# Neighbourhood attention: edge strips of the image take 12 key rows instead of 15

## The chip, the cores and the metric

The kernel runs on one core of one Trainium2 chip. The metric is the device time of one launch in microseconds (us); lower is better. Engines are named as the profile names them: PE is TensorE, PEld its weight loads, ACT is ScalarE, DVE is VectorE, POOL is GpSimd, and SP is the SyncE queue that issues nearly all DMAs.

## What is computed

One encoder layer on two sequences, an image of 64 x 64 tokens and one of 16 x 64, with shared weights. After a modulated RMS norm the tokens are projected to two head groups. Group A, the part that changes here, is a 2-D neighbourhood attention with 8 heads of 64: each query at row r sees 8 key rows, beginning at `clip(r - 4, 0, rows - 8)`, and 16 key columns. The reference, cut:

```python
def row_step(args):
    r, q_r = args
    start = jnp.clip(r - kh // 2, 0, rows - kh)            # kh = 8
    k_rows = lax.dynamic_slice_in_dim(kg, start, kh, axis=2)
    v_rows = lax.dynamic_slice_in_dim(vg, start, kh, axis=2)
    k_blk = k_rows[:, :, :, k_idx]                         # 32 columns for each block of 16 queries
    v_blk = v_rows[:, :, :, k_idx]
    s = jnp.einsum('bhnqd,bhrnkd->bhnqrk', q_b, k_blk)
    bias = jnp.transpose(bias_c[:, dr], (0, 2, 3, 1, 4))   # learned, -inf outside the window
    p = softmax(s + bias over the 8 x 32 keys)
    return jnp.einsum('bhnqrk,bhrnkd->bhnqd', p, v_blk)
```

Group B is a two-directional retention; both groups meet in an output projection. All is float32.

## The kernel before

The program runs five stages one after the other: modulation, the projections of attention, those of retention with its backward scan, `attention_stage` (L971), and `out_stage` with the output projection. The first two thirds of the time are projections; `attention_stage` lasts from about 2126 to 2664 us of the span. Only this stage is changed.

**Strips, bodies, units.** Queries are taken in strips of 8 rows. A strip needs the keys of at most 15 rows, and before the change each strip loads 15 (`KR`). There are ten strips (`STRIPS`, L57): six inner ones, two at the top of the two images, two at the bottom. Two strips are one body, its halves; four heads are one group. So each of the two groups has three inner bodies, a top body and a bottom body, ten bodies in all: bodies 0 to 2 and 5 to 7 are inner, 3 and 8 top, 4 and 9 bottom. A body has 8 units, four column blocks of 16 query columns in each half. A unit is 128 queries (8 x 16) times four heads. The two outer column blocks see 24 key columns (360 keys), the two middle ones 32 (480 keys). The keys are cut into chunks of 8 columns by 15 rows, 120 keys each, three chunks in outer units and four in middle ones (`CHUNKS`, L53).

**One unit on the engines.** For each head PE multiplies the queries' high and low part with the keys (`score`, L1276: two matmuls of 360 or 480 columns); DVE adds the bias table and takes the minimum (`add_bias`, L1199); ACT makes the exponential and writes it in chunk order (`exponentiate`, L1150); PE transposes each chunk (`turn`, L1290: one matmul each); ACT (even heads) or DVE (odd heads) takes the chunks out of PSUM (`take_out`, L1164 and L1209); PE multiplies them with the values (`value`, L1299: two matmuls of 64 columns for each chunk). DVE scales the unit's output (`scale_unit`, L1216). PE's order is written out by hand in `unit` (L1313): the transposes of two heads, the scores of the next unit, then values and transposes in turns. One PSUM bank and one buffer stand behind each of the two `take_out` engines, so a value matmul waits for its `take_out`, and scores wait for the keys of the next strip (`k_in`) where a half begins.

**SP's order.** For each half, SP waits until the scores of the same half of the body before are done, then loads queries (two DMAs, L1035) and keys (one DMA, L1037); it waits until that half's values are done and loads the values (one DMA, L1043); then it waits for the outputs of the half before and stores them (L1049). SP does one thing after the other. `refill` (L1070) stands in this order too: the bias tables of inner, top and bottom strips differ, there are two table slots, and after bodies 2, 3, 4 and 7 SP copies a masked table over a slot (L1073, 2400 KB), waits for it, and issues 24 small DMAs with the biases (L1066). The next body's loads are behind it: during bodies 3, 4, 5 and 8 the loads for the first half of the following body are issued only after a refill.

**Last body.** In body 9, ACT and DVE also split the output weights into two parts, once for each unit (`make_hi` L243, `make_lo` L247, at the end of `unit`).

Of the kernel before, what the change touches and what calls it, by code (L numbers as in the profile page):

```python
# [43 lines left out]
KR, KC = 15, 32  # L44
KEYS = KR * KC
# [14 lines left out]
    + [(S_ROWS - QR, S_ROWS - KR), (S_ROWS + P_ROWS - QR, S_ROWS + P_ROWS - KR)]  # L60
# [10 lines left out]

T_CREDIT, O_CREDIT = 1, 2

# [897 lines left out]
def attention_stage(nc, qT_d, kT_d, v_d, bias_rows, ident, masked_d, w_out, na_d):  # L971
# [4 lines left out]
    with ExitStack() as ctx:  # L976
# [6 lines left out]
        v_strip = sb("v_strip", [P, 2, W // 8, GW])  # L983
# [25 lines left out]
        GROUP_KEYS = KR * 8  # L1009
# [10 lines left out]
        def _(sp):  # L1020
# [9 lines left out]
            def load_qk(b, half):  # L1030
# [21 lines left out]
            def fill(n, kinds=range(3)):  # L1052
# [3 lines left out]
                for r in range(QR):  # L1056
# [4 lines left out]
                    else:  # L1061
                        key0, dr0 = min(r - 4, 0) + KR - QR, min(r - 4, 0) - r + WIN_H - 1
# [14 lines left out]
            def body(b):  # L1077
                for half in range(2):
                    load_qk(b, half)
                    load_v(b, half)  # L1080
# [17 lines left out]
            for g in range(NH // GH):  # L1098
# [6 lines left out]
                body(b0 + INNER)  # L1105
                refill(3 * g + 2, b0 + INNER - 1)
                body(b0 + INNER + 1)
# [41 lines left out]
        def _(act):  # L1149
            def exponentiate(b, j):  # L1150
# [13 lines left out]
            def take_out(b, j):  # L1164
                act.wait_ge(probs_turned, STEPS * b + j + 1)
                at_least(act, valued, STEPS * b + j - 1)
                chunks = CHUNKS[KIND[j // GH % COLS]]
                nc.scalar.activation(probs_T[0:GROUP_KEYS, 0, 0:chunks].rearrange("p c q -> p (c q)"),
                                     t_banks[0][0:GROUP_KEYS, 0:chunks].rearrange("p c q -> p (c q)"),
                                     ACT.Copy).then_inc(turned_act, 1)  # L1170

            def unit(b, u, split=False):
                j = GH * u
                take_out(b, j)
                exponentiate(b, j + GH)
                exponentiate(b, j + GH + 1)
                take_out(b, j + 2)
                exponentiate(b, j + GH + 2)
                exponentiate(b, j + GH + 3)
                if split:  # L1180
                    w_out.make_hi(act, u)

            act.sem_inc(turned_act, T_CREDIT)
            for j in range(GH):
                exponentiate(0, j)
            for u in range(UNITS):
                unit(0, u)
            with act.Fori(1, BODIES - 1) as b:
                for u in range(UNITS):
                    unit(b, u)  # L1190
            for u in range(UNITS - 1):
                unit(BODIES - 1, u, True)
            take_out(BODIES - 1, STEPS - GH)
            take_out(BODIES - 1, STEPS - GH + 2)
# [3 lines left out]
        def _(dve):  # L1198
            def add_bias(b, slot, j):  # L1199
# [3 lines left out]
                keys = KR * WIDTH[kind]  # L1203
# [493 lines left out]
```

## Time and profile before

| | us |
|---|---|
| median of 3 runs (3209.3 to 3222.52) | 3218.47 |
| the profiled execution, its own time | 3212.37 |
| its span in the profile | 3210.5 |
| PE busy in the span | 3096.3 (96%) |
| DVE, ACT, POOL busy | 1411.8, 853.0, 463.8 |
| mean granted TensorE clock | 0.982 |

The profile shows the profiled execution. Its own time is 1.9 us more than its span. A busy PE is the union of its matmuls' times, which overlap; what one instruction costs in a full stream is read from the distance between starts, not from its duration. The granted clock is 1.00 at 2.4 GHz and 0.50 at 1.2 GHz. Times in windows and timelines count from the start of the span.

### The profile page before, as it was taken

The page shows a single profiled execution, that of the slowest core. Times are in us where ns is not written, and L with a number is a line of the kernel's source. Part 1 is how long each engine was busy: PE and PEld are TensorE (multiplying, and loading weights), DVE is VectorE, ACT ScalarE, POOL GpSimd, SP SyncE. Part 2 cuts the span into 40 slices and gives each one's busy share as a digit, 9 for nine tenths or more (in the row PEclk, how much of TensorE's full clock was granted, in tenths as well). Part 3 has the DMA queues.
Part 4 walks back from the last instruction along what each step waited for, and adds up shares of the span by engine and source line. Part 5 has one row for each costly group of instructions (what it writes and reads, how often), then busy time and mean ns, then how long its engine had stood idle before and what let it go on. Part 6 is the DMA issues. An engine that isn't in the chain of part 4 may idle for free. (4 is left out here: it accounts for less than half of the span.)

```text
span 3210.5 us, 50204 instructions
## 1 busy us (share of the span) xinstructions
PE 3096.3 (96%) x16672; PEld 2631.2 (82%) x16672; DVE 1411.8 (44%) x3183; ACT 853.0 (27%) x1832; POOL 463.8 (14%) x462
## 2 busy tenths in 40 slices
PE   5899999999998999999999999969999997999999
PEld 1788888888887888888888888859999996888887
DVE  2434343333334433333333333336665665655554
ACT  2223232323232211111111111125555562111110
POOL 0111111111111000000000000012223322222221
PEclk8999999999999999999999999989999998999999
DMA  7344544454446222222222222257788755666664
GB/s 293 121 146 140 165 139 148 138 170 137 147 141 205 75 81 81 81 81 81 81 75 75 78 78 81 81 151 205 209 248 243 217 177 174 202 202 203 204 203 142
DMA packets 218221, 473.48 MB, mean 147 GB/s; under 512 B 27092, under 2 KB 92628, under 8 KB 213078
## 3 DMA queue, kind: packets, MB, share of 16 engines
q1 hardware_dynamic: 217016, 468.66, 45.7%
q0 software_dynamic: 1152, 4.19, 0.4%
q8 instruction: 23, 0.38, 0.1%
q14 instruction: 30, 0.25, 0.0%
HBM read 301.92 MB, written 170.85 MB: 147 GB/s over the span
## 5 line engine op out<-in xcount | busy, mean ns | idle before, releaser
L299 PE MATMUL proj<-w_att_hi,a_h_hi 128*128 128x512 f32 x2560 | 1025.5, 401 | 18.1 <-DVE w_att_lo L275 10.4
L299 PE MATMUL proj<-w_att_hi,a_h_lo 128*128 128x512 f32 x2560 | 1001.9, 391 | 0.0
L299 PE MATMUL proj<-w_att_lo,a_h_hi 128*128 128x512 f32 x2560 | 1000.3, 391 | 0.0
L299 PEld LDWEIGHTS proj<-w_att_hi,a_h_hi 128*128 128x128 f32 x2560 | 483.2, 189 | 111.2 <-DVE w_att_lo L275 11.7
L299 PEld LDWEIGHTS proj<-w_att_hi,a_h_lo 128*128 128x128 f32 x2560 | 482.1, 188 | 103.7
L299 PEld LDWEIGHTS proj<-w_att_lo,a_h_hi 128*128 128x128 f32 x2560 | 483.6, 189 | 92.5
L1308 PE MATMUL o_bank<-v_strip,probs_T 120*128 120x64 f32 x2240 | 295.4, 274 | 7.3 <-DVE probs_T L1213 5.2
L1308 PEld LDWEIGHTS o_bank<-v_strip,probs_T 120*128 120x128 f32 x2240 | 284.2, 194 | 19.6 <-DVE probs_T L1213 11.7
L1603 PE MATMUL o_proj<-w_out_hi,o_m_hi 128*128 128x512 f32 x640 | 256.8, 401 | 2.5 <-DVE o_m_lo L1524 2.5
L1125 POOL CAST q_block<-q_strip 128x512 fp32r<-128x512 f32 x80 | 48.8, 610 | 1444.3 <-DMA q_strip<-qT_d 1128.9
L1603 PE MATMUL o_proj<-w_out_hi,o_m_lo 128*128 128x512 f32 x640 | 253.4, 396 | 0.0
L1603 PE MATMUL o_proj<-w_out_lo,o_m_hi 128*128 128x512 f32 x640 | 253.2, 396 | 0.0
L1158 ACT ACTIVATE probs<-biased,neg_max 128x360 f32<-128x360 f32 (+1 forms) x320 | 204.0, 638 | 122.6 <-DVE neg_max L1204 117.2
L488 POOL TENSOR_TENSOR qk_stat<-qk_stat,minus_half 128x8 f32<-128x8 f32 x80 | 131.2, 1640 | 538.2 <-DVE qk_stat L549 538.2
L820 DVE TENSOR_TENSOR weighted<-r_so,within 128x512 f32<-128x512 f32 x40 | 27.7, 692 | 399.3 <-PE r_so L906 399.3
L1213 DVE COPY probs_T<-t_bank 120x384 f32<-120x384 f32 (+1 forms) x160 | 99.8, 624 | 186.4 <-PE t_bank L1295 178.4
L1204 DVE CUSTOM_DVE_ANT_0 biased<-s_bank,bias_tables 128x360 f32<-128x360 f32 (+1 forms) x320 | 171.4, 590 | 17.5 <-PE s_bank L1286 16.7
L1286 PE MATMUL s_bank<-k_strip,q_block 128*128 128x360 f32 (+1 forms) x640 | 146.8, 373 | 22.7 <-DMA bias_tables<-bias_rows 18.7
L388 ACT ACTIVATE a_h_full<-a_h_full,a_mod_now 128x128 f32<-128x128 f32 x320 | 127.7, 482 | 149.1 <-POOL a_mod_now L374 145.7
L767 ACT ACTIVATE raw<-proj 128x512 f32<-128x512 f32 x80 | 47.6, 597 | 445.4 <-PE proj L299 445.4
L1295 PE MATMUL t_bank<-ident,probs 128*120 128x128 f32 x1120 | 165.1, 276 | 0.0
L509 ACT ACTIVATE qk_squares<-proj 128x512 f32<-128x512 f32 x80 | 47.9, 598 | 410.8 <-PE proj L299 410.8
(131 smaller groups left out, 3486.1 us busy)
## 6 DMA issues: line engine op xcount, KB each, us to landing
k_strip<-kT_d SPq DMA_DIRECT2D x20, 1920.0 KB, 11.7
a_x<-in_x SPq DMA_DIRECT2D x40, 512.0 KB, 4.5
a_xT<-in_xT SPq DMA_DIRECT2D x40, 512.0 KB, 5.1
h_d<-a_h_hi SPq DMA_DIRECT2D x40, 512.0 KB, 2.7
h_d<-a_h_lo SPq DMA_DIRECT2D x40, 512.0 KB, 3.4
kT_d<-k_parts SPq DMA_DIRECT2D x80, 256.0 KB, 4.5
q_strip<-qT_d SPq DMA_DIRECT2D x40, 512.0 KB, 7.1
o_x<-in_x SPq DMA_DIRECT2D x40, 512.0 KB, 3.9
```

What stands on the lines that cost most here:

```text
L299: last = self.nc.tensor.matmul(bank, h[:, par, k, :], w[:, k, cols], start=(k == 0 and j == 0), stop=(k == KB - 1 and j == 2))
L388: last = self.nc.scalar.activation(self.h_full[:, k * P:(k + 1) * P], self.h_full[:, k * P:(k + 1) * P], ACT.Identity, scale=self.mod_now[ ...
L488: nc.gpsimd.tensor_tensor(stat[:, 2, a, :], stat[:, 1, a, :], exps[:, 0:NH], ALU.pow).then_inc(rstd_made, 1)
L509: nc.scalar.activation(squares[:, a, :], banks[a][:], ACT.Square).then_inc(squared, 1)
L1125: nc.gpsimd.tensor_copy(hi, src).then_inc(q_placed, 1)
L1158: nc.scalar.activation(probs[:, j % 4, 0:keys].rearrange("p (c r w) -> p c r w", r=KR, w=8), biased[:, j % 4, 0:keys].rearrange("p (r c w) ...
L1204: nc.vector.tensor_tensor_reduce(out=biased[:, j % 4, 0:keys], in0=s_banks[j % 4][:, 0:keys], in1=table(slot, kind)[:, j % GH, :], scale=1 ...
L1213: nc.vector.tensor_copy(probs_T[0:GROUP_KEYS, 1, 0:chunks], t_banks[1][0:GROUP_KEYS, 0:chunks]).then_inc(turned_dve, 1)
L1286: last = nc.tensor.matmul(s_banks[h][:, 0:KR * width], q_block[:, u % 2, part, h, :], keys[:, :, k0:k0 + width], start=(part == 0), stop=( ...
L1295: last = nc.tensor.transpose(t_banks[j % 2][0:GROUP_KEYS, c, :], probs[:, j % 4, c * GROUP_KEYS:(c + 1) * GROUP_KEYS], ident[:])
L1308: last = nc.tensor.matmul(o_banks[u % 2][:, cols], probs_T[0:GROUP_KEYS, j % 2, c, :], v_strip[0:GROUP_KEYS, u // COLS, K0[u % COLS] // 8 ...
L1603: last = nc.tensor.matmul(banks[2 * par + n][:], m[:, par, k, :], w[:, k, n * 512:(n + 1) * 512], start=(k == 0 and j == 0), stop=(k == KB ...
```

## The change

Edge strips (top and bottom) use 12 key rows (`ER`): rows 0 to 11 at a top edge, the last 12 at a bottom edge. Outer column blocks there keep three chunks, now of 8 columns by 12 rows (96 keys, 288 in all). Middle blocks have 384 keys, in three chunks of 4 rows by 32 columns (128 keys each) instead of four chunks of 120. `exponentiate` writes these chunks in the order row, column in a group of 8, group; it reads its input with a step of 8 elements there. The values of the middle blocks have to lie in the same order in partitions, so `v_strip` gets 12 slots instead of 8, and the load of an edge strip's values is eight DMAs instead of one: two of 96 partitions by 3 KB and six of 128 partitions by 1 KB. Keys of an edge strip are 12 rows instead of 15. Inner strips are as before. Because edge and inner bodies now differ, PE's and ACT's loops over bodies are cut: in each group the first two inner bodies stay in a loop, the third and the two edge bodies are written out. `next_edge` tells `unit` which shape the next unit's scores have. The rest of the diff passes `edge` along in `add_bias`, `take_out` and DVE's `body`, and sets the bias tables of the bottom edge for 12 rows.

```diff
+ER = 12
...
-    + [(S_ROWS - QR, S_ROWS - KR), (S_ROWS + P_ROWS - QR, S_ROWS + P_ROWS - KR)]
+    + [(S_ROWS - QR, S_ROWS - ER), (S_ROWS + P_ROWS - QR, S_ROWS + P_ROWS - ER)]
...
+V_SLOTS = 12
+EDGE_SLOTS = [[0, 1, 2], [3, 4, 8], [9, 10, 11], [5, 6, 7]]
+INNER_V_LOADS, EDGE_V_LOADS = 16, 16 * 8
+
 T_CREDIT, O_CREDIT = 1, 2
+
+
+def strip_shape(column, edge):
+
+    kind = KIND[column]
+    if not edge:
+        chunks = CHUNKS[kind]
+        return KR, chunks, KR * 8, [K0[column] // 8 + c for c in range(chunks)]
+    if kind == 1:
+        return ER, 3, 4 * KC, EDGE_SLOTS[column]
+    return ER, CHUNKS[kind], ER * 8, EDGE_SLOTS[column]
...
-        v_strip = sb("v_strip", [P, 2, W // 8, GW])
+        v_strip = sb("v_strip", [P, 2, V_SLOTS, GW])
...
+            def load_qk(b, half, edge=False):
+                keys = (ER if edge else KR) * W
...
-                sp.dma_start(k_strip[:, half].bitcast(F32),
-                             kT_d[:, heads, bass.ds(k0 * W, KR * W)]).then_inc(k_in[half], 16)
-
-            def load_v(b, half):
+                sp.dma_start(k_strip[:, half, :, 0:keys].bitcast(F32),
+                             kT_d[:, heads, bass.ds(k0 * W, keys)]).then_inc(k_in[half], 16)
+
+            def load_v(b, half, edge=False):
                 g, q0, k0 = rows_of(b, half)
                 wait_apart(sp, valued, STEPS * b + HALF_STEPS * (half - 1))
-                sp.dma_start(v_strip[0:GROUP_KEYS, half].rearrange("p c n -> p (c n)"),
-                             v_flat[g, bass.ds(k0 * 8, GROUP_KEYS), :]).then_inc(v_in[half], 16)
+                if not edge:
+                    sp.dma_start(v_strip[0:KR * 8, half, 0:W // 8].rearrange("p c n -> p (c n)"),
+                                 v_flat[g, bass.ds(k0 * 8, KR * 8), :]).then_inc(v_in[half], 16)
+                    return
+                for c in (0, 5):
+                    sp.dma_start(v_strip[0:ER * 8, half, c:c + 3].rearrange("p c n -> p (c n)"),
+                                 v_flat[g, k0 * 8:(k0 + ER) * 8, c * GW:(c + 3) * GW]).then_inc(v_in[half], 16)
+                for column in (1, 2):
+                    c = K0[column] // 8
+                    for slot, r in zip(EDGE_SLOTS[column], range(k0, k0 + ER, 4)):
+                        sp.dma_start(v_strip[:, half, slot],
+                                     v_d[g, r:r + 4, :, c:c + 4].rearrange("r w c n -> (r w) c n")
+                                     ).then_inc(v_in[half], 16)
...
-                chunks = CHUNKS[KIND[j // GH % COLS]]
-                keys = chunks * GROUP_KEYS
-                nc.scalar.activation(probs[:, j % 4, 0:keys].rearrange("p (c r w) -> p c r w", r=KR, w=8),
-                                     biased[:, j % 4, 0:keys].rearrange("p (r c w) -> p c r w", r=KR, w=8),
-                                     ACT.Exp, scale=-1.0,
+                rows, chunks, group, _ = strip_shape(j // GH % COLS, edge)
+                turned_in, raw = probs[:, j % 4, 0:chunks * group], biased[:, j % 4, 0:chunks * group]
+                if group == 4 * KC:
+                    turned_in = turned_in.rearrange("p (x y c) -> p x y c", x=rows, y=8)
+                    raw = raw.rearrange("p (x c y) -> p x y c", x=rows, y=8)
+                else:
+                    turned_in = turned_in.rearrange("p (c x y) -> p c x y", x=rows, y=8)
+                    raw = raw.rearrange("p (x c y) -> p c x y", x=rows, y=8)
+                nc.scalar.activation(turned_in, raw, ACT.Exp, scale=-1.0,
...
+            for g in range(NH // GH):
+                b0 = g * G_BODIES
+                if g == 0:
+                    body(0, False, False)
+                with act.Fori(b0 + (g == 0), b0 + INNER - 1) as b:
+                    body(b, False, False)
+                body(b0 + INNER - 1, False, True)
+                body(b0 + INNER, True, True)
+                if g < NH // GH - 1:
+                    body(b0 + INNER + 1, True, False)
+                else:
+                    body(b0 + INNER + 1, True, False, units=UNITS - 1, split=True)
...
-                        last = nc.tensor.matmul(s_banks[h][:, 0:KR * width], q_block[:, u % 2, part, h, :],
-                                                keys[:, :, k0:k0 + width], start=(part == 0), stop=(part == 1))
+                        last = nc.tensor.matmul(s_banks[h][:, 0:rows * width], q_block[:, u % 2, part, h, :],
+                                                keys[:, 0:rows, k0:k0 + width], start=(part == 0), stop=(part == 1))
...
-                for c in range(CHUNKS[KIND[j // GH % COLS]]):
-                    last = nc.tensor.transpose(t_banks[j % 2][0:GROUP_KEYS, c, :],
-                                               probs[:, j % 4, c * GROUP_KEYS:(c + 1) * GROUP_KEYS], ident[:])
+                _, chunks, group, _ = strip_shape(j // GH % COLS, edge)
+                for c in range(chunks):
+                    last = nc.tensor.transpose(t_banks[j % 2][0:group, c, :],
+                                               probs[:, j % 4, c * group:(c + 1) * group], ident[:])
                 last.then_inc(probs_turned, 1)
...
-                    last = nc.tensor.matmul(o_banks[u % 2][:, cols], probs_T[0:GROUP_KEYS, j % 2, c, :],
-                                            v_strip[0:GROUP_KEYS, u // COLS, K0[u % COLS] // 8 + c, cols],
+                    last = nc.tensor.matmul(o_banks[u % 2][:, cols], probs_T[0:group, j % 2, c, :],
+                                            v_strip[0:group, u // COLS, slots[c], cols],
...
-            with pe.Fori(0, BODIES - 1) as b:
-                for u in range(UNITS):
-                    unit(b, u)
-            for u in range(UNITS):
-                unit(BODIES - 1, u, u == UNITS - 1)
+            score(0, 0, False)
+            for g in range(NH // GH):
+                b0 = g * G_BODIES
+
+                before = g * (INNER * INNER_V_LOADS + 2 * EDGE_V_LOADS)
+                edges = before + INNER * INNER_V_LOADS
+                with pe.Fori(b0, b0 + INNER - 1) as b:
+                    body(b, False, False, INNER_V_LOADS * (b - b0 + 1) + before)
+                body(b0 + INNER - 1, False, True, edges)
+                body(b0 + INNER, True, True, edges + EDGE_V_LOADS)
+                body(b0 + INNER + 1, True, False, edges + 2 * EDGE_V_LOADS)
```

## Rows read from the trace of the kernel before

**Rows 1.** The page: head and busy time of each engine.
```profile
span 3210.5 us, 50204 instructions
PE 3096.3 (96%) x16672; PEld 2631.2 (82%) x16672; DVE 1411.8 (44%) x3183; ACT 853.0 (27%) x1832; POOL 463.8 (14%) x462
```
**Rows 2.** Busy time by stretch, bodies 3 to 6, 9: length, engines, clock, DMA share, GB/s.
```profile
2305.30:2355.30 50.00, 49.87 (x402) 47.89 (x402) 30.73 (x96) 29.74 (x80) 15.03 (x16) 1.00 0.84 248
2355.30:2405.40 50.10, 49.97 (x403) 47.99 (x403) 30.73 (x96) 29.75 (x80) 15.01 (x16) 1.00 0.85 243
2405.40:2461.30 55.90, 52.79 (x403) 50.71 (x402) 30.96 (x96) 29.89 (x80) 17.24 (x20) 0.95 0.86 260
2461.30:2513.20 51.90, 51.77 (x401) 49.54 (x401) 30.99 (x96) 29.91 (x80) 17.14 (x20) 0.96 0.81 241
...
2613.20:2661.60 48.40, 47.83 (x384) 45.51 (x384) 36.11 (x94) 33.83 (x80) 9.40 (x10) 1.00 0.22 73
```
**Rows 3.** Timeline of PE, body 2: the first transposes of five successive units (start, length).
```profile
2255.32 0.82 PE L1295 MATMUL t_bank<-ident,probs 128*120 128x128 f32 x6
...
2261.18 1.04 PE L1295 MATMUL t_bank<-ident,probs 128*120 128x128 f32 x8
...
2268.29 1.04 PE L1295 MATMUL t_bank<-ident,probs 128*120 128x128 f32 x8
...
2274.92 0.82 PE L1295 MATMUL t_bank<-ident,probs 128*120 128x128 f32 x6
...
2280.32 0.82 PE L1295 MATMUL t_bank<-ident,probs 128*120 128x128 f32 x6
```
**Rows 4.** Timeline of SP: keys behind body 3's refill, body 4's refill and keys.
```profile
2332.65 0.61 SPq L1037 DMA_DIRECT2D k_strip<-kT_d  x1
...
2360.13 0.43 SPq L1073 DMA_DIRECT2D bias_tables<-masked_d  x1
2372.03 11.13 SPq L1066 DMA_DIRECT2D bias_tables<-bias_rows  x24
...
2384.51 0.61 SPq L1037 DMA_DIRECT2D k_strip<-kT_d  x1
```
**Rows 5.** Landing, SP's DMAs by tile: keys behind a refill, values without and with one.
```profile
DMA to landing us min/median/max: 11.4/11.4/11.4
DMA to landing us min/median/max: 7.6/7.6/7.7
DMA to landing us min/median/max: 9.1/12.3/15.5
```
**Rows 6.** Timeline of PE: scores of the next body's first unit, bodies 0, 3, 4, 5.
```profile
2200.37 1.58 PE L1286 MATMUL s_bank<-k_strip,q_block 128*128 128x360 f32 x8 [1.01 <-DMA k_strip<-kT_d]
2350.52 1.57 PE L1286 MATMUL s_bank<-k_strip,q_block 128*128 128x360 f32 x8
2400.53 1.56 PE L1286 MATMUL s_bank<-k_strip,q_block 128*128 128x360 f32 x8
2453.80 1.60 PE L1286 MATMUL s_bank<-k_strip,q_block 128*128 128x360 f32 x8 [3.01 <-DMA k_strip<-kT_d]
```
**Rows 7.** Busy time by stretch: the 10 us after the stall in body 5.
```profile
2455.20:2465.40 10.20, 10.20 (x46) 9.71 (x45) 4.25 (x14) 4.36 (x13) 1.89 (x2) 0.50 1.03 265
```
**Rows 8.** Groups by line and shape, attention stage: count, busy us, mean ns, idle before.
```profile
L1158 ACT ACTIVATE probs<-biased,neg_max 128x480 f32<-128x480 f32 x160 | 109.9, 688 | 58.1 <-DVE neg_max L1204 56.8
L1204 DVE CUSTOM_DVE_ANT_0 biased<-s_bank,bias_tables 128x480 f32<-128x480 f32 x160 | 95.9, 653 | 1.4 <-PE s_bank L1286 0.9 <-issue 0.2
L1158 ACT ACTIVATE probs<-biased,neg_max 128x360 f32<-128x360 f32 x160 | 94.1, 589 | 64.5 <-DVE neg_max L1204 60.4 <-PE t_bank L1295 4.0
L1213 DVE COPY probs_T<-t_bank 120x384 f32<-120x384 f32 x80 | 44.5, 557 | 82.8 <-PE t_bank L1295 74.9 <-DMA bias_tables<-bias_rows 7.6
L1168 ACT ACTIVATE probs_T<-t_bank 120x384 f32<-120x384 f32 x80 | 38.7, 484 | 52.1 <-PE t_bank L1295 52.1
L245 ACT ACTIVATE w_out_hi<-w_out_raw 128x1024 fp32r<-128x1024 f32 x8 | 8.4, 1044 | 0.0
```

More of the change, by code:

```diff
@@ L1075, in refill, with body @@
                 fill(n)
-            def body(b):
+            def body(b, edge=False):
                 for half in range(2):
-                    load_qk(b, half)
-                    load_v(b, half)
+                    load_qk(b, half, edge)
+                    load_v(b, half, edge)
                     store_pass(b - 1, half)
@@ L1170, in take_out, with unit @@
                                      ACT.Copy).then_inc(turned_act, 1)
-            def unit(b, u, split=False):
+            def unit(b, u, edge, next_edge, split=False):
                 j = GH * u
[L1174 to L1179, printed above, removed]
+                take_out(b, j, edge)
+                exponentiate(b, j + GH, next_edge)
+                exponentiate(b, j + GH + 1, next_edge)
+                take_out(b, j + 2, edge)
+                exponentiate(b, j + GH + 2, next_edge)
+                exponentiate(b, j + GH + 3, next_edge)
@@ L1180, in unit, with body @@
                 if split:
                     w_out.make_hi(act, u)
+            def body(b, edge, next_edge, units=UNITS, split=False):
+                for u in range(units):
+                    unit(b, u, edge, next_edge if u == UNITS - 1 else edge, split)
             act.sem_inc(turned_act, T_CREDIT)
             for j in range(GH):
-                exponentiate(0, j)
-            for u in range(UNITS):
-                unit(0, u)
-            with act.Fori(1, BODIES - 1) as b:
-                for u in range(UNITS):
-                    unit(b, u)
@@ L1191, in _ @@
[L1191 to L1194, printed above, removed]
+                exponentiate(0, j, False)
+            for g in range(NH // GH):
[10 more added lines that the diff above has]
+                    body(b0 + INNER + 1, True, False, units=UNITS - 1, split=True)
@@ L1195, in _ @@
+            take_out(BODIES - 1, STEPS - GH, True)
+            take_out(BODIES - 1, STEPS - GH + 2, True)
             w_out.make_hi(act, UNITS - 1)
@@ L1227, in scale_unit, with unit, body @@
                                         ALU.mult).then_inc(scaled, 1)
[L1229 removed]
+            def unit(b, slot, next_slot, u, edge, next_edge, first=False, split=False):
                 j = GH * u
[L1231 removed]
+                take_out(b, j + 1, edge)
                 for k in range(4):
[L1233 removed]
+                    add_bias(b, next_slot, j + GH + k, next_edge)
                 if not first:
                     scale_unit(b, u - 1)
[L1236 removed]
+                take_out(b, j + 3, edge)
                 if split:
                     w_out.make_lo(dve, u)
[L1240 removed]
+            def body(b, slot, next_slot, edge, next_edge, fill=None, units=UNITS, first=False, split=False):
                 for u in range(units):
@@ L1245, in body @@
                         dve.wait_ge(tables_in[fill], 48 * QR)
-                    unit(b, slot, next_slot if u == UNITS - 1 else slot, u, first and u == 0, split)
+                    last = u == UNITS - 1
+                    unit(b, slot, next_slot if last else slot, u, edge, next_edge if last else edge, first and u == 0,
+                         split)
             for k in range(3):
@@ L1327, in _ @@
-            pe.wait_ge(first_in, 16 * QR)
-            score(0, 0)
-            with pe.Fori(0, BODIES - 1) as b:
-                for u in range(UNITS):
-                    unit(b, u)
-            for u in range(UNITS):
-                unit(BODIES - 1, u, u == UNITS - 1)
+                    score(b, u + 1, next_edge)
+                value(b, j, edge, v_loads)
+                turn(b, j + 2, edge)
+                value(b, j + 1, edge, v_loads)
+                turn(b, j + 3, edge)
+                value(b, j + 2, edge, v_loads)
@@ new lines, in unit, with body @@
+                value(b, j + 3, edge, v_loads)
+            def body(b, edge, next_edge, v_loads):
+                for u in range(UNITS):
+                    unit(b, u, edge, next_edge if u == UNITS - 1 else edge, v_loads,
+                         isinstance(b, int) and b == BODIES - 1 and u == UNITS - 1)
+            pe.wait_ge(first_in, 16 * QR)
+            score(0, 0, False)
[8 more added lines that the diff above has]
+                body(b0 + INNER + 1, True, False, edges + 2 * EDGE_V_LOADS)
```

81 lines of the change are left out of this document (34 added, 47 removed).

## The prediction

> **What bounds the kernel now.** I read the page's head first: PE is busy 96% of the span, the next engine, DVE, 44% [rows 1]. That says where to look, not what an edit is worth, so I cut the attention stage into bodies [rows 2]: in bodies 3 and 4 PE is busy 49.9 of 50 us at full clock, DVE 31, ACT 30. Inside a body PE sets the pace. The DMA share is 0.84 to 0.86 in the refill bodies 3 to 5 and 0.22 in body 9; the former is the second thing to watch. Third, PE's timeline shows what a unit costs [rows 3]; fourth, SP's timeline and the landings show when the next body's keys arrive behind a refill [rows 4, 5]; last, the scores that begin each body show whether PE waited for them [rows 6].
>
> **What PE saves.** The starts in [rows 3] give four unit lengths: 5.86 (three chunks, next unit's scores 480 wide), 7.11 (four, 480), 6.63 (four, 360), 5.40 (three, 360). Dropping the fourth chunk of four heads (4 transposes, 8 value matmuls) is worth 7.11 - 5.86 = 1.25 or 6.63 - 5.40 = 1.23, say 1.24 us a unit. Narrower scores: 5.86 - 5.40 = 0.46 for 8 matmuls of 120 columns less, 0.48 ns a column. A strip has two middle and two outer units:
> - chunks: 2 x 1.24 = 2.48 us;
> - scores: 2 x 8 x 96 columns + 2 x 8 x 72 columns, 2688 x 0.48 ns = 1.29 us.
>
> Together 3.8 us a strip of 25.0, 7.5 us a body (50.0 to 42.5), and with four edge bodies (3, 4, 8, 9) **30 us if PE stays the bound everywhere**. The new units last 5.86 - 0.37 = 5.49 us (next unit 384 wide) or 5.40 - 0.28 = 5.12 (288 wide); three-chunk units, with their short waits for `take_out`, are already in these differences. Chunks of 128 or 96 keys instead of 120 keep the instruction count, so I charge them nothing.
>
> **DVE and ACT.** A 480-wide bias add takes 653 ns, a 480-wide exponential 688, a 360-wide one 589 [rows 8]; the slope, 0.83 ns an element, gives 609 for 384 elements read in order. DVE needs about 4 x 0.55 + 2 x 0.56 + 0.6 = 3.9 us of a 5.5 us unit, ACT 4 x 0.61 + 2 x 0.48 = 3.4 us: hidden under PE, with less cover than before. The middle blocks' exponential now reads with a step of 8 elements, which no row shows. From below, 609 ns; from above, the longest row of ACT in this stage, 1044 ns for 1024 elements. A gain is excluded, since it handles as many elements as the contiguous read. I take 609, as the pass is the same and only addresses differ; the upper end is a rival. Here a rule speaks against the change: the Trainium skill, "SBUF — State Buffer", section "Door 1: The DMA port swizzle", says that reads that move to a new 16-byte line with each access pay a penalty, which for float32 begins at a step of over four elements. It gives no figure, and no run here shows it yet.
>
> In body 9 ACT and DVE also split the output weights, ACT's part 1044 ns a unit [rows 8], and are busy 34 and 36 us of 48 [rows 2]. With units of 5.1 to 5.5 us I charge 0.2 us of waits a unit, 1.5 us: body 9 gains 6.
>
> **Written-out loops.** Nothing: body 9 of PE and three bodies of each group on DVE are written out already, and body 9 is not longer than a looped body [rows 2].
>
> **DMAs and SP.** Keys: 12/15 of 1920 KB. Values: eight DMAs of 1344 KB together instead of one of 960. The refill's 24 issues take 11.13 us [rows 4], 0.46 each, so seven more cost SP 3.2 us a strip. Queued behind them on SP is the store, which waits for the previous outputs anyway; the refill begins 4.8 us after its body's start (2360.13 against 2355.30 in body 4) [rows 2, 4], and eight issues, 3.7 us, fit in front of it. Transfer: from below, no more than the one DMA's 7.6 us; from above, by bytes, 1.4 times that, 10.6, plus the 3.2 [rows 5]. Without a refill the values have most of a half, over 13 us. I cost them at nothing there; if that cover were gone, each late us would be one on PE.
>
> **What the shorter bodies uncover.** A refill's duration does not shrink with its body. Count from the start of a body to when its unit 7 needs the next body's keys: 45.2 us before (2350.52 - 2305.30) [rows 2, 6]. After: 42.5 - 5.12 + 0.6 for transposes = 37.9.
> - Body 3: keys issued at 2332.65, landed 11.4 later, 38.8 after the start [rows 2, 4, 5]. At 12 rows they are some 1.2 us shorter (a fifth of their part of the 11.4, which the queries share): 37.6 against 37.9, just in time. The values behind land at most 15.5 after issue [rows 5], 43.6; with 1.4 times the bytes perhaps 44 to 45, against 42.5 + 0.6 + 1.5 = 44.6 for the first value matmul. I count no stall, at most 1 us. PE's wait of 1.01 us in body 0 [rows 6] was followed by scores at the usual 1.58 us.
> - Body 8: the same sequence; the same.
> - Body 4: the next body is inner, with all 15 rows. Keys issued at 2384.51 landed at 2395.9, 40.6 after 2355.3 [rows 2, 4, 5]; needed at 37.9. **A wait of 2.7 us that is not there before.** Body 5 shows what follows: there the keys were 3.01 us late [rows 6], the clock was then 0.50 for 10 us [rows 7], and body 5 lasted 55.9 instead of 50.0 and body 6 51.9 [rows 2], 7.8 us in all, 4.8 beside the wait. So body 4 gains 7.5 - 2.7 - 4.8 = 0.0 us.
> - Body 5's own stall: the same refill, no shorter body. Its slower beginning gives its keys up to 2 us of cover, a backlog of DMA could take as much. Zero.
>
> **Sum.** Body 3 7.5, body 4 0, body 8 7.5, body 9 6.0: 21 us. The profiled execution's own time, 3212.4, becomes 3191; the median of the runs is 6.1 us above that execution, so 3218.5 - 21 = **3197 us**.
>
> **Rivals.**
> 1. *All refill bodies stall.* The values' extra DMAs or the saturated queues (0.84 over 50 us is 42 us of transfers, a whole new body) put the keys of bodies 3 and 8 behind by 2 us or more as well. For it: the DMA share and the 0.3 us margin. Against: half of a refill is 24 small DMAs, in which the queue can drain. Each then gives back 2.7 + 4.8: gain 6, 3212 us. Chance 0.17.
> 2. *The stepped read costs, and is felt.* ACT makes two exponentials before the `take_out` of the third head, for which PE waits; at 1044 ns that comes 2 x 0.43 = 0.87 us later in each of 16 units with a middle block next: 14 us, gain 7, 3211 us. For it: ACT's `take_out` has hardly any cover in a three-chunk unit. Against: ACT is busy only 30 of 50 us [rows 2]. The penalty is the one that the Trainium skill's page "SBUF — State Buffer" names in the section above. Chance 0.12.
> 3. *Slower: ACT becomes the bound in middle blocks.* The place is the stepped exponential; the point, 4e + 0.97 = 5.49, e = 1.13 us. Beyond it each 0.1 us costs 0.4 in 16 units. At 1.6 us (2.6 times the ordered read) it costs 30 us more than at 1.13, where some 7 of gain are left: 3241 us. Against: no row of 1024 elements is that slow. Chance 0.06.
> 4. *No stall at all.* Body 4's keys are in time, since queues shift: 30 - 1.5, and if body 5's stall goes too, up to 36: 3183 to 3190 us. Against: the refill's chain is serial. Chance 0.13.
>
> My forecast has 0.52.
>
> **How the numbers follow.** Runs of before spread over 0.4%, so about 0.5% (16 us) can be told from no change. The forecast's own spread is 3190 to 3206, from 0 to 2 us of stalls in bodies 3 and 8, body 5's 2 us either way, body 9 and the runs' scatter; most of it and rival 4 are faster by over 0.5%, and its upper end and rivals 1 and 2 within: 0.6 faster, 0.32 same, 0.08 slower. The range, 3183 to 3214, takes in rival 4's bound below and rivals 1 and 2 above; rival 3 and scatter are left out.
>
> **What would show it.** Starts of units in edge bodies 5.5 and 5.1 us apart instead of 5.4 to 7.1, bodies 3 and 8 near 42.5 us; body 4 with a wait on `k_strip` of 2 to 4 us and a clock of 0.50 behind it; the 384-wide exponential near 0.61 us; value loads that are not the last wait. I am wrong if edge units are not shorter, if that exponential is over 0.8 us with PE waiting for ACT, or if bodies 3 and 8 show a clock of 0.50.

## The result: slower by 0.3%, and the profile after

The changed kernel takes 3226.85 us (median of 20 runs, 3220.3 to 3233.1) where the kernel before takes 3216.98 (20 runs, 3207.5 to 3222.5). The ratio is 1.0031, 95% interval 1.0024 to 1.0039: it is slower, by less than the 0.5% bound, and outside the forecast's range of 3183 to 3214 us. The profiled execution took 3228.77 us, its span is 3226.7.

The page's head, to be read against [rows 1], shows that PE does less, by 10 us and 192 matmuls, in a span that is longer.

```profile
span 3226.7 us, 49324 instructions
PE 3086.4 (96%) x16480; PEld 2621.7 (81%) x16480; DVE 1398.6 (43%) x3183; ACT 862.9 (27%) x1832; POOL 462.9 (14%) x462
```

The first transposes of PE in the first units of body 3 give the unit lengths: 5.80, 5.80, 5.16 and 5.14 us, where they were 5.86, 7.11, 6.63 and 5.40 [rows 3].

```profile
2313.26 0.82 PE L1338 MATMUL t_bank<-ident,probs 128*96 128x128 f32 x6
...
2319.06 0.82 PE L1338 MATMUL t_bank<-ident,probs 128*128 128x128 f32 x6
...
2324.86 0.83 PE L1338 MATMUL t_bank<-ident,probs 128*128 128x128 f32 x6
...
2330.02 0.82 PE L1338 MATMUL t_bank<-ident,probs 128*96 128x128 f32 x6
...
2335.16 0.82 PE L1338 MATMUL t_bank<-ident,probs 128*96 128x128 f32 x6
```

So PE's part of the change is there. But the bodies are no shorter. The next view gives bodies 3, 4, 5, 6 and 9 by stretch, and last the 13.7 us that begin with body 3's wait [rows 2, 7] (columns as there: length; PE, PEld, DVE, ACT, POOL busy; clock; DMA share; GB/s):

```profile
2313.26:2363.78 50.52, 46.47 (x354) 44.81 (x354) 27.04 (x96) 32.07 (x80) 14.93 (x16) 0.91 0.82 234
2363.78:2415.83 52.05, 46.95 (x353) 45.25 (x354) 27.70 (x96) 32.35 (x80) 14.94 (x16) 0.92 0.87 247
2415.83:2476.97 61.14, 52.30 (x403) 50.08 (x403) 31.23 (x96) 29.89 (x80) 17.21 (x20) 0.92 0.88 249
2476.97:2526.99 50.02, 49.88 (x402) 47.90 (x402) 30.81 (x96) 29.69 (x80) 17.10 (x20) 1.00 0.81 240
2626.61:2677.92 51.31, 45.49 (x335) 42.76 (x336) 32.43 (x94) 36.36 (x80) 9.41 (x10) 0.92 0.25 82
2355.10:2368.80 13.70, 13.15 (x59) 13.09 (x60) 5.98 (x22) 5.31 (x14) 2.73 (x5) 0.50 1.07 297
```

Bodies 3 and 4 hold 46 to 47 us of PE's work, some of it at half clock, in 50.5 and 52.1 us. The rest went into waits for the next body's keys. PE's timeline shows the scores for the first unit behind bodies 0, 3, 4, 5 and 8 [rows 6], with the idle time before them in brackets:

```profile
2203.98 1.97 PE L1328 MATMUL s_bank<-k_strip,q_block 128*128 128x360 f32 x8 [2.37 <-DMA k_strip<-kT_d]
2355.65 2.26 PE L1328 MATMUL s_bank<-k_strip,q_block 128*128 128x288 f32 x8 [2.94 <-POOL q_block L1154]
2409.45 2.48 PE L1328 MATMUL s_bank<-k_strip,q_block 128*128 128x360 f32 x8 [4.23 <-issue]
2469.99 2.77 PE L1328 MATMUL s_bank<-k_strip,q_block 128*128 128x360 f32 x8 [8.70 <-DMA k_strip<-kT_d]
2618.48 2.26 PE L1328 MATMUL s_bank<-k_strip,q_block 128*128 128x288 f32 x8 [2.31 <-issue]
```

Every body with a refill (3, 4, 5 and 8) now ends in a wait of 2.3 to 8.7 us. The names in brackets differ, but each time it is the keys: behind body 3 they landed at 2355.6, behind body 4 at 2409.4, behind body 8 at 2618.4, each time 0.1 us before the scores. SP's timeline in body 3 shows how they came late [rows 4]:

```profile
2313.46 1.55 SPq L1064 DMA_DIRECT2D v_strip<-v_d  x2
2315.05 3.80 SPq L1069 DMA_DIRECT2D v_strip<-v_d  x6
2318.90 0.59 SPq L1076 DMA_DIRECT2D na_d<-na_out  x1
2319.53 0.43 SPq L1100 DMA_DIRECT2D bias_tables<-masked_d  x1
2330.79 11.23 SPq L1093 DMA_DIRECT2D bias_tables<-bias_rows  x24
2342.07 1.30 SPq L1051 DMA_DIRECT2D q_strip<-qT_d  x2
2343.41 0.61 SPq L1053 DMA_DIRECT2D k_strip<-kT_d  x1
```

The same place in the kernel before, the masked copy of body 3 and the bias DMAs behind it:

```profile
2310.13 0.43 SPq L1073 DMA_DIRECT2D bias_tables<-masked_d  x1
2319.80 11.49 SPq L1066 DMA_DIRECT2D bias_tables<-bias_rows  x24
```

The keys behind bodies 3, 4 and 5 took this long after the change from issue to landing (SP's DMAs by tile, [rows 5]):

```profile
DMA to landing us min/median/max: 12.2/12.2/12.2
DMA to landing us min/median/max: 14.4/14.4/14.4
DMA to landing us min/median/max: 19.8/19.8/19.8
```

The masked copy is issued 6.3 us after the body's start (4.8 before) and takes 11.3 us (9.7 before, from 2310.13 to 2319.80), the keys follow 30.2 us after the start and land 12.2 later. That makes 42.3 us, where the forecast had put the need at 37.9; PE in fact began to wait 39.4 us after the start. Next, groups of the attention stage by line and shape [rows 8]:

```profile
L1191 ACT ACTIVATE probs<-biased,neg_max 128x480 f32<-128x480 f32 x96 | 66.0, 688 | 36.5 <-DVE neg_max L1244 35.6
L1191 ACT ACTIVATE probs<-biased,neg_max 128x384 f32<-128x384 f32 x64 | 62.0, 972 | 18.5 <-DVE neg_max L1244 18.5
...
L1244 DVE CUSTOM_DVE_ANT_0 biased<-s_bank,bias_tables 128x384 f32<-128x384 f32 x64 | 32.2, 553 | 0.8 <-PE s_bank L1328 0.4
```

The stepped exponential takes 972 ns, where 609 had been taken; the bias add is as forecast.

The table gives the profiled execution of every kernel. A body's length, in us, runs from its first transposes to the next body's; "3 to 5" and "8, 9" are sums:

| kernel | body 0 | 3 | 4 | 5 | 3 to 5 | 8, 9 | ratio to before (95%) |
|---|---|---|---|---|---|---|---|
| before | 61.1 | 50.0 | 50.0 | 55.9 | 155.9 | 98.4 | 1 |
| before, again | 64.4 | 50.0 | 50.0 | 59.8 | 159.8 | 98.4 | |
| after | 65.8 | 50.5 | 52.1 | 61.1 | 163.7 | 101.2 | 1.0031 (1.0024 to 1.0039) |
| after, again | 61.6 | 47.4 | 54.9 | 61.1 | 163.3 | 101.0 | |
| exponential in order | 62.8 | 49.7 | 54.9 | 58.8 | 163.4 | 97.4 | 1.0027 (1.0013 to 1.0041) |
| values in one DMA | 65.8 | 43.7 | 50.6 | 62.5 | 156.8 | 95.0 | 1.0004 (0.9992 to 1.0015) |
| after, loads first | 69.2 | 43.8 | 48.0 | 52.2 | 143.9 | 93.4 | 0.9961 (0.9941 to 0.9981) |
| the same, weights split early | 64.7 | 43.8 | 52.7 | 51.8 | 148.3 | 87.7 | 0.9941 (0.992 to 0.9961) |
| before, loads first | 61.6 | 50.0 | 50.0 | 50.0 | 150.1 | 98.4 | 0.9984 (0.9975 to 0.9994) |
| before, both loops written out | 64.5 | 50.0 | 56.4 | 57.7 | 164.1 | 98.4 | 1.0028 (1.0018 to 1.0039) |
| before, PE's alone | 65.6 | 50.0 | 54.8 | 61.2 | 166.0 | 98.4 | 1.0023 (1.0012 to 1.0034) |
| before, ACT's alone | 61.9 | 50.0 | 50.0 | 55.4 | 155.4 | 98.4 | 1.0002 (0.9991 to 1.0013) |
| before, both, loads first | 64.8 | 50.0 | 50.0 | 50.0 | 150.1 | 98.4 | 0.9979 (0.997 to 0.9988) |
| after, edges in a loop | 61.6 | 51.2 | 46.1 | 62.8 | 160.1 | 101.0 | 1.0026 (1.0013 to 1.0039) |

"Again" are second profiled executions of the two kernels (3217.74 and 3222.51 us). Body 5's wait belongs to both kernels and differs by 4 us between the two executions of the kernel before; body 0's goes with the execution and not with the code; in the changed kernel bodies 3 and 4 trade 3 us with each other. So 4 us in "3 to 5" between two rows say nothing by themselves.

> The kernel before once more, for a second profile of body 0. If the wait at the end of body 0 (1.0 us before, 2.4 us and a slow clock after the change) differs from execution to execution, it may now be over 2 us; if it belongs to the code, it is about 1 us and body 0 lasts 61 us.

> The changed kernel once more, for a second profile. Bodies 3, 4, 5 and 8 should again end in a wait for keys and the clock at 0.50 (49 to 52, 52, 59 to 61 and 50 us); body 0 about 66 us if its longer wait belongs to the code, 61 to 66 if it varies.

### The profile page after: what moved, and what is told of

The parts are those of the page before. It is cut to its first block and busy times, and to the rows that moved or that the text cites. A ratio compares the mean times of both kernels' runs of the same rounds, so it can differ in the third digit from the quotient of the medians.

```text
span 3226.7 us, 49324 instructions
## 1 busy us (share of the span) xinstructions
PE 3086.4 (96%) x16480; PEld 2621.7 (81%) x16480; DVE 1398.6 (43%) x3183; ACT 862.9 (27%) x1832; POOL 462.9 (14%) x462
## 3 DMA queue, kind: packets, MB, share of 16 engines
q1 hardware_dynamic: 224640, 468.66, 45.6%
## 5 line engine op out<-in xcount | busy, mean ns | idle before, releaser
L1352 PE MATMUL o_bank<-v_strip,probs_T 120*128 120x64 f32 (+2 forms) x2112 | 287.8, 279 | 15.3 <-ACT probs_T L1199 8.6
L1352 PEld LDWEIGHTS o_bank<-v_strip,probs_T 120*128 120x128 f32 (+2 forms) x2112 | 276.5, 199 | 29.6 <-ACT probs_T L1199 13.4
L1191 ACT ACTIVATE probs<-biased,neg_max 128x360 f32<-128x360 f32 (+3 forms) x320 | 218.4, 683 | 136.9 <-DVE neg_max L1244 130.5
L1328 PE MATMUL s_bank<-k_strip,q_block 128*128 128x360 f32 (+3 forms) x640 | 144.7, 372 | 39.2 <-DMA bias_tables<-bias_rows 18.7
L1253 DVE COPY probs_T<-t_bank 120x384 f32<-120x384 f32 (+3 forms) x160 | 95.4, 596 | 190.6 <-PE t_bank L1338 182.4
L1244 DVE CUSTOM_DVE_ANT_0 biased<-s_bank,bias_tables 128x360 f32<-128x360 f32 (+3 forms) x320 | 161.7, 555 | 36.2 <-PE s_bank L1328 34.5
L1338 PE MATMUL t_bank<-ident,probs 128*120 128x128 f32 (+2 forms) x1056 | 162.1, 281 | 0.0
```

What stands on the lines that cost most here:

```text
L1191: nc.scalar.activation(turned_in, raw, ACT.Exp, scale=-1.0, bias=neg_max[:, j % 4:j % 4 + 1], accum_out=sums[:, j // GH % 4, j % GH:j % GH ...
L1244: nc.vector.tensor_tensor_reduce(out=biased[:, j % 4, 0:keys], in0=s_banks[j % 4][:, 0:keys], in1=table(slot, kind)[:, j % GH, 0:keys], sc ...
L1253: nc.vector.tensor_copy(probs_T[0:group, 1, 0:chunks], t_banks[1][0:group, 0:chunks]).then_inc(turned_dve, 1)
L1328: last = nc.tensor.matmul(s_banks[h][:, 0:rows * width], q_block[:, u % 2, part, h, :], keys[:, 0:rows, k0:k0 + width], start=(part == 0), ...
L1338: last = nc.tensor.transpose(t_banks[j % 2][0:group, c, :], probs[:, j % 4, c * group:(c + 1) * group], ident[:])
L1352: last = nc.tensor.matmul(o_banks[u % 2][:, cols], probs_T[0:group, j % 2, c, :], v_strip[0:group, u // COLS, slots[c], cols], start=(c == ...
```

## The experiments

**Exponential in order.** Edge strips keep three chunks of 128, but the exponential writes in the order in which it reads; this kernel leaves out the regrouping, so its keys meet the values of other columns.

```diff
-                    turned_in = turned_in.rearrange("p (x y c) -> p x y c", x=rows, y=8)
-                    raw = raw.rearrange("p (x c y) -> p x y c", x=rows, y=8)
+                    pass
```

> The changed kernel, but the exponential of middle blocks on edge strips reads its input in order, without the step of 8; the keys then meet values of other columns, so the output of those strips is left wrong, all shapes and counts are the same. Theory (the refill in front of the next body's loads sets bodies 3, 4, 5 and 8, the stepped exponential only adds to it): the 384-wide exponential falls from 972 to about 610 ns, units with a middle block next from 5.80 to 5.50 us, body 9 from 51.3 to about 45 us, bodies 3, 4 and 8 stay at 50 to 52 us because their last units wait longer instead; about 6 us less than the changed kernel, 3221 us. Rival (the exponential is the main cause): also bodies 3 and 8 fall below 46 us, 15 to 20 us less in all.

The group by line of this kernel:

```profile
L1190 ACT ACTIVATE probs<-biased,neg_max 128x384 f32<-128x384 f32 x64 | 38.9, 609 | 18.2 <-DVE neg_max L1243 18.2
```

In order it takes the 609 ns of the forecast's slope, so the step of 8 costs 363 ns, 60%. Units with a middle block next last 5.50 and 5.53 instead of 5.80. Yet "3 to 5" is unchanged: the faster PE only waits longer for the keys (3.2, 5.8 and 5.0 us behind bodies 3, 4 and 8, where it had been 2.9, 4.2 and 2.3). Body 9, where ACT also splits weights, lasts 45.9 instead of 51.3. The ratio can't be told from that of the change; the 6 us that had been expected are not shown.

**Values in one DMA.** One DMA of 128 partitions per edge strip takes the place of eight. This kernel leaves out the placing of the values by chunk, so its chunks meet other values.

```diff
-EDGE_SLOTS = [[0, 1, 2], [3, 4, 8], [9, 10, 11], [5, 6, 7]]
+EDGE_SLOTS = [[0, 1, 2], [1, 2, 3], [3, 4, 5], [5, 6, 7]]
...
+                k0 = min(k0, S_ROWS)
+                sp.dma_start(v_strip[:, half, 0:W // 8].rearrange("p c n -> p (c n)"),
+                             v_flat[g, k0 * 8:k0 * 8 + P, :]).then_inc(v_in[half], 16)
```

> The changed kernel with the values of an edge strip loaded by one DMA of 128 partitions by 8 KB (1024 KB) instead of eight; the slots of the middle blocks then hold values of other columns and rows. Theory (the eight issues hold SP for 5.4 us and push the refill and all behind it): refills begin 1.5 us earlier after their body's start and the keys land 2 to 3 us earlier; the waits at the end of bodies 3 and 8 (now 2.9 us) shrink to 0 to 1 us and their clock stays at 1.00, body 4's wait stays above 2 us; 8 to 14 us less than the changed kernel. Rival (the eight DMAs are hidden, the refill alone is too long for a body of 43 us): less than 4 us less, all four stalls stay.

SP's timeline in body 3, which begins at 2311.03:

```profile
2315.33 0.43 SPq L1094 DMA_DIRECT2D bias_tables<-masked_d  x1
2325.20 11.79 SPq L1087 DMA_DIRECT2D bias_tables<-bias_rows  x24
2338.33 0.60 SPq L1053 DMA_DIRECT2D k_strip<-kT_d  x1
```

The ratio is 1.0004: with 1.0031 for the change, the eight DMAs cost 0.0027 x 3217 = 8.7 us, by the two intervals some 4 to 13. Bodies 3 and 8 last 43.7 and 43.8 and do not wait. The masked copy begins 4.3 us after the body's start and takes 9.9 us; the keys land 38.8 us after the start, 0.4 us before PE needs them. PE's program is cut here as in the change, so it is the eight DMAs without which bodies 3 and 8 do not stall. The run doesn't separate their issue time from their bytes (1344 KB against 1024) and smaller packets.

**Loads before the biases.** In these two runs SP issues the next body's queries and keys of the first half right behind the masked copy, ahead of the 24 bias DMAs, once in the change and once in the kernel before.

```diff
 def refill(n, b):
...
-                wait_apart(sp, masked_placed, 16 * n)
-                fill(n)
...
                     load_qk(b, half, edge)
+                    if n is not None and half == 0:
+                        wait_apart(sp, masked_placed, 16 * n)
+                        fill(n)
                     load_v(b, half, edge)
```

> The changed kernel, with SP's order altered: after the copy of the masked table is issued, the next body's queries and keys for the first half are loaded, and only then the 24 bias DMAs are issued. Same DMAs, same bytes. Theory (the keys are late because they stand behind the refill on SP): no wait of over 1 us for keys at the end of bodies 3, 4, 5 and 8, no fall of the clock there; bodies 3, 4 and 8 at 43 to 45 us, body 5 at 50; 25 to 35 us less than the changed kernel, about 3195 us. Rival (the DMA engines are saturated in these bodies, so order does not help): waits of 2 us or more move to values or tables, less than 10 us less.

> The kernel before with the same altered order on SP. Theory: its only stall behind a refill, at the end of body 5, goes, 8 us less than the kernel before, 3209 us. Rival (saturated DMA engines): the stall stays, 0 to 2 us.

Busy time by stretch of the change with this order, bodies 3, 4, 5, 8 and 9:

```profile
2317.34:2361.09 43.75, 42.62 (x355) 41.09 (x355) 26.68 (x96) 31.91 (x80) 15.03 (x16) 1.00 1.03 263
2361.09:2409.04 47.95, 44.14 (x354) 42.24 (x354) 26.88 (x96) 32.09 (x80) 15.01 (x16) 0.98 1.06 273
2409.04:2461.28 52.24, 52.11 (x401) 49.84 (x402) 31.00 (x96) 29.91 (x80) 17.33 (x20) 0.95 1.03 277
2561.16:2604.95 43.79, 42.64 (x354) 41.12 (x354) 26.77 (x96) 31.95 (x80) 15.04 (x16) 1.00 1.01 261
2604.95:2654.58 49.63, 43.48 (x336) 40.47 (x336) 32.09 (x94) 36.24 (x80) 9.50 (x10) 0.97 0.31 89
```

Bodies 3 and 8 lose their waits and last 43.8 at full clock. Body 4 still waits: DVE waits 5.1 us for the bias tables, which this order makes late. From 1.0031 to 0.9961 is 22.5 us, a little less than the 25 to 35 expected; in the kernel before the same order brings 0.0016, 5 us, which is body 5's wait. So the keys behind the refills held the change back. Nor were the DMA engines saturated over these bodies: the DMA share rises to 1.03 and 1.06 and the rate to 263 and 273 GB/s in bodies 3 and 4, where the change as it stood had 0.82 and 0.87, 234 and 247. Against the kernel before in the same order (0.9984) the change is ahead by 7 us, with intervals that just overlap. Body 9 moves little, from 51.3 to 49.6.

**Output weights split early.** This is the change with loads first, and ACT and DVE split the output weights in body 7 instead of body 9.

```diff
-                body(b0 + INNER - 1, False, True)
+                body(b0 + INNER - 1, False, True, split=g == NH // GH - 1)
...
-                    body(b0 + INNER + 1, True, False, units=UNITS - 1, split=True)
+                    body(b0 + INNER + 1, True, False, units=UNITS - 1)
```

> The kernel of e3 with the splitting of the output weights moved from the units of body 9 to those of body 7, an inner body. Theory (in body 9 the stepped exponentials, 972 ns, and the 1046 ns of the split make ACT late for PE): body 9 falls from 49.6 to 43 or 44 us, body 7 rises by 0.5 to 1 us; about 5 us less than e3, 3199 us. Rival (body 9 is long for another reason, its loads or the slow clock): body 9 stays over 47 us, no gain.

Bodies 8 and 9 of this kernel:

```profile
2564.73:2610.57 45.84, 44.08 (x354) 42.65 (x354) 28.06 (x97) 32.63 (x81) 15.05 (x16) 0.96 1.00 256
2610.57:2652.43 41.86, 40.48 (x336) 38.84 (x336) 24.61 (x87) 29.85 (x72) 9.41 (x10) 1.00 0.32 100
```

Body 9 falls from 49.6 to 41.9. This version beats both kernels, 0.9941, although in body 4 PE waited 6.0 us for a `take_out` of DVE, which stood behind the bias tables. It is ahead of the kernel before with loads first (0.9984) as well; whether that kernel would gain from the early split too was not run.

**Written-out loops alone.** The kernel before, all strips with 15 rows, with PE's and ACT's loops cut as in the change, and 12 value slots.

```diff
-            with pe.Fori(0, BODIES - 1) as b:
...
+                with pe.Fori(b0, b0 + INNER - 1) as b:
+                    body(b, False, False, INNER_V_LOADS * (b - b0 + 1) + before)
+                body(b0 + INNER - 1, False, True, edges)
+                body(b0 + INNER, True, True, edges + EDGE_V_LOADS)
+                body(b0 + INNER + 1, True, False, edges + 2 * EDGE_V_LOADS)
```

> The kernel before with only the loops of PE and ACT cut as in the change and 12 value slots; every strip has 15 rows, 360 and 480 keys and one value DMA. Theory (the loops cost nothing): within 2 us of the kernel before, bodies 1 to 8 as before. Rival (the written-out code, fetched by DMA, delays the beginning of the stage or single units): 3 us or more slower, body 0 at 65 us as in the changed kernel, or units longer by some tenths.

The ratio is 1.0028: the same work is 9 us slower, where "nothing" had been expected. Body 4 ends in a wait that the kernel before has in neither execution. The page counts 43 packets on the instruction queue, 0.70 MB, 16 KB each (23 before, 41 in the change). The next three runs take this apart; the first two have the eight value slots of before, the last has twelve.

**PE's loop alone, ACT's loop alone, and both with loads first.**

> The kernel before with only PE's loop over the bodies cut as the change cuts it (a loop over two bodies, three bodies written out, per group of heads); ACT's loop and the eight value slots stay as before, all strips use 15 rows. Theory: what cost 9 us in the run with both loops cut is PE's longer program: its blocks come as 16 KB packets on the instruction queue (43 packets there, 23 before), each on one DMA engine for about 1.1 us, and a key load that is in flight then lands late (18.7 us instead of 13.0 in body 3). Then the whole loss is here: ratio 1.002 to 1.004, 40 to 43 instruction packets, the first unit of body 5 waits for its keys behind body 4 (unit 7 of body 4 over 8 us). Rival, that ACT's cut or the twelve value slots cost it: ratio 1.000 within 0.001, about 23 packets, body 4 at 50.0 us.

> The kernel before with only ACT's loop over the bodies cut as the change cuts it; PE's loop and the eight value slots as before, all strips 15 rows. Theory (PE's program costs it): ratio 1.000 within 0.001, since ACT's program of a body has about 50 instructions against some 700 of PE, at most a few more instruction packets than 23, body 4 at 50.0 us. Rival, that ACT's cut costs it: ratio 1.002 to 1.004 and a wait behind body 4.

> The run with both loops cut and all strips at 15 rows (ratio 1.0028), with one thing more: on SP the queries and keys of the next body's first half go ahead of the 24 bias DMAs of a refill, as in the run of the kernel before in that order (ratio 0.9984). Theory, that the longer program costs time by keys that land late: the keys of bodies 4, 5 and 9 then leave about 12 us earlier, so the late landing is covered, and bodies 3, 4 and 8 take 50.0 us: ratio 0.998 to 0.9995. Rival, that PE itself waits for its instructions at each block or loop entry: the 9 us stay beside the gain of the order: ratio 1.000 to 1.002, with stops in PE's rows that no key load ends.

DMA queues and issues (count, KB, median us to landing) from body 1 to the end of body 8, with PE's loop cut:

```profile
q8 instruction: 20, 0.33, 0.3%
q14 instruction: 11, 0.09, 0.1%
...
k_strip<-kT_d SPq DMA_DIRECT2D x16, 1920.0 KB, 13.5
...
bias_tables<-masked_d SPq DMA_DIRECT2D x4, 2400.0 KB, 13.3
```

The same view with ACT's loop cut. There is no q8 line, so no 16 KB packet; nor is there one in the kernel before, whose keys land after 11.5 us and masked copies after 10.8:

```profile
q14 instruction: 17, 0.14, 0.1%
...
k_strip<-kT_d SPq DMA_DIRECT2D x16, 1920.0 KB, 11.5
...
bias_tables<-masked_d SPq DMA_DIRECT2D x4, 2400.0 KB, 10.5
```

The cost comes with PE's program: 1.0023 against 1.0002, with the eight slots in both. No share of the slots shows (1.0028 with twelve). Single transfers show where: the second keys of body 2 land after 14.9 us with PE's loop cut (11.3 before, 11.5 with ACT's), the masked copy of body 3 after 11.9 (9.7, 9.5), the second keys of body 3 after 19.1 (13.0, 12.2). One 16 KB packet of 1.07 to 1.10 us lies inside each of the three. PE itself does not wait for its program there: bodies 1, 2 and 3 last 50.1, 50.0 and 50.0. And with the keys issued earlier, no cost of the two cut loops shows: 0.9979 against 0.9984 with the loops as before.

**Edges in a loop.** The change with a shorter program on PE.

```diff
-                with pe.Fori(b0, b0 + INNER - 1) as b:
+                with pe.Fori(b0, b0 + INNER) as b:
...
+                if g < NH // GH - 1:
+                    with pe.Fori(b0 + INNER, b0 + INNER + 2) as b:
+                        body(b, True, False, EDGE_V_LOADS * (b - b0 - INNER + 1) + edges)
```

> The change with a shorter program on PE: the three inner bodies in one loop and the first group's two edge bodies in another, where the first unit of the next body always scores 15 rows (the extra columns of an edge body are not read; 8 matmuls of 72 columns, 0.24 us each time); everything else, and what is computed, as in the change. Theory: fewer blocks of program are fetched (some 30 instruction packets against 41), key loads in bodies 2 to 5 land 1 to 5 us earlier, and 3 to 6 us of the 9 come back: ratio 1.001 to 1.002. Rival, that the program's length is not what counts: ratio 1.003 as for the change, within 0.0005.

Bodies 3, 4 and 5, and SP's masked copy in body 3:

```profile
2307.56:2358.77 51.21, 46.99 (x354) 45.30 (x354) 27.03 (x96) 32.17 (x80) 14.92 (x16) 0.90 0.80 229
2358.77:2404.89 46.12, 44.63 (x354) 42.91 (x354) 27.33 (x96) 32.27 (x80) 14.99 (x16) 0.96 0.83 256
2404.89:2467.66 62.77, 51.60 (x402) 49.38 (x402) 31.22 (x96) 29.84 (x80) 17.22 (x20) 0.92 0.92 252
...
2313.48 0.43 SPq L1100 DMA_DIRECT2D bias_tables<-masked_d  x1
2324.78 12.46 SPq L1093 DMA_DIRECT2D bias_tables<-bias_rows  x24
```

The page counts 32 instruction packets instead of 41. Body 4, for which no 16 KB packet comes, lasts 46.1 us instead of 52.1 and 54.9; the next keys land 41.2 us after its start instead of 45.6 and 46.2. Body 5, where PE enters the next loop and three packets come before the keys are issued, gives part of it back. The ratio, 1.0026, lies in the rival's band, and its interval holds most of the theory's as well: on the whole kernel this run decides nothing, on body 4 it agrees with the theory. In body 3 it speaks against it: no 16 KB packet lies inside the masked copy, which still takes 11.3 us, and the body lasts 51.2. What lengthens the copy there comes with the eight value DMAs; by what means isn't known.

## Why the prediction was wrong

The forecast was 3197 us, the median 3227. In the profiled execution bodies 3 to 5, 8 and 9 miss the forecast by 31.6 us: 8.0 in body 3, 2.1 in body 4, 5.2 in body 5, 7.4 in body 8, 8.9 in body 9. By the prediction's own steps:

- **What PE saves: the mechanism right, the size a little off.** Forecast 5.49 and 5.12 us a unit and 42.5 a body; measured 5.80 and 5.15, and 43.75 where a body runs free. The 0.3 us in four units of a body are the stepped exponential (5.50 and 5.53 in order). The saving is 6.25 us a body instead of 7.5.
- **"Eight issues, 3.7 us, fit in front of it", and the values "at nothing": the step that failed in bodies 3 and 8.** The issues take 5.4 us (2313.46 to 2318.85), 0.67 each and not 0.46, so the refill starts 1.5 us later, and the keys stand behind it. The masked copy is 1.6 us longer as well. With one DMA, copy and keys come as early as in the kernel before and neither body waits. Price 8.7 us on the whole kernel, 13 us in bodies 3 and 8 of the profiled executions.
- **"Just in time" for bodies 3 and 8: failed with it.** 37.6 was forecast for body 3, 42.3 measured: 1.5 by the issues, 1.6 by the masked copy, 1.9 by the keys' landing, less 0.3 of the bias issues and gaps. Of the 1.9, 1.2 is the shortening at 12 rows, which did not show here. Without the eight DMAs the margin of 0.4 us agrees with the 0.3 forecast by luck: keys and need both come over 1 us later than forecast (38.8 and 39.2). That both bodies stall is rival 1 (chance 0.17), and of its two causes the values' DMAs rather than saturated queues; its price, 4.8 us for the clock beside the wait, was right in kind: the clock was 0.50 for 13.7 us from body 3's wait on. Its time of 3212 kept a gain in body 9 that did not come.
- **DVE and ACT: one term mis-sized; it failed body 9.** 609 ns was taken, 972 measured, near the upper end of 1044. The rule of the Trainium skill, "SBUF — State Buffer", "Door 1: The DMA port swizzle", that a read which moves to a new 16-byte line each time pays, agrees with these numbers. Rival 2 priced it at 0.87 us in each of 16 units; outside body 9 it is 0.3. In body 9 it is felt nearly in full: PE waits 5.6 us for ACT's `take_out`, and the body lasts 51.3 us, 45.9 with the read in order. With loads first it lasts 49.6, and 41.9 with the split moved away, where 42.4 was forecast. "Body 9 gains 6" failed; it lost 3.
- **Written-out loops, "Nothing": failed in the kernel before.** There PE's longer program costs 7.4 to 9 us (1.0023 and 1.0028), by transfers that land late. Body 9 was no evidence for "nothing", since nothing waits for keys in it. How much of this is in the changed kernel stays open: a shorter program brought 1.0026 instead of 1.0031, which can't be told apart, and of its bodies 3 to 5 only body 4 got shorter.
- **Body 4, gain 0: nearly.** A wait came where it was placed, 4.2 us instead of 2.7 (6.8 in the second execution), and the body is 2 us longer (4.9).
- **Body 5, "Zero": failed.** It lasted 61.1 us twice, where before it lasted 55.9 and 59.8.

Sum of "3 to 5": forecast 148.4, measured 163.7; of bodies 8 and 9: forecast 84.9, measured 101.2. The first is paced by the loads behind the refills: with the keys issued earlier it is 143.9. With that and the split moved, the whole kernel is 0.9941 x 3217 = 3198 us. That this is the forecast's number is chance, as 5 us of it are the order's own gain in the kernel before. The parts don't simply add: values, program and exponential all push on the same wait, and taking one away moves some of the wait to the next body.

## What to carry to other kernels

Where the loads of the next stage stand in one chain that takes nearly as long as the compute (here copy, 24 issues and keys, 38.8 of 50 us), a shorter body saves only what that chain lets it: follow it to its landing before counting PE's saving. The DMA share alone does not tell: at 0.82 bodies stalled, at 1.03 with another order they did not. A longer program is traffic too, and a DMA split into several is issue time for all that stands behind it on its queue. Then move the load that the next stage needs first to the front of the queue. Here the order alone brought 5 us, the smaller work alone lost 10, and both together gained 12.5.

## What the hardware showed unexpectedly

With PE's loop cut, a 16 KB packet of program lasts 0.9 to 1.4 us in the attention stage, and transfers with one inside landed later than in the kernel before: 2.2 to 6.1 us in the three named above, about 1 us in the masked copy of body 8 (10.8 against 9.8). Why it can be more than the packet's own length is not known; no run took it apart. For the second keys a pile-up is a rival: the first keys, too, left 3.0 us later after the body's start (30.4 against 27.3). The Trainium skill, "Runtime: NRT & Kernel Launch", section "Instruction fetch mechanics", says that the cost of crossing a 16 KiB block is mostly hidden, and that kernels prefer full unrolling where possible. For PE that agrees with bodies 1 to 3 of this run, which kept their 50 us. Of transfers beside it these sentences say nothing; here they made the kernel 7.4 us slower.
